# A three-block network: the order of the first loads, the store in four pieces, and where the weight remainders of the MLPs are formed

## The chip, the core and the metric

One core of a Trainium2 chip runs the whole program in one launch. TensorE (PE) multiplies matrices and loads its weights in a stream of its own (PEld); VectorE (DVE), ScalarE (ACT) and GpSimd (POOL) do the elementwise work; SyncE (SP) issues the DMAs. Each engine takes its instructions in the order of its own program, and the engines tell each other by semaphores. The metric is the device time of one execution in microseconds, lower is better. The kernel before takes 4020.56 us, the median of three runs (4020.33 to 4021.47).

## The reference

A sequence of 512 tokens of width 1024 goes through three blocks in fp32. The reference, cut to the parts that the change touches:

```python
def rmsnorm(x, w):
    y = xf * rsqrt(mean(xf * xf, axis=-1) + EPS)
    return y * w

def conv_glu(u, w_in, conv_w, conv_b, w_out):
    gate, val = split(u @ w_in, 2)
    return (silu(dwconv_centred(gate, conv_w, conv_b)) * val) @ w_out
...
x = x + hgrn2_mixer(rmsnorm(x, norm1[0]), ..., lb, ...)      # first block: gated linear attention (GLA)
x = x + conv_glu(rmsnorm(x, norm2[0]), ...)                  # its MLP: ffn0
x = x + mamba2_mixer(rmsnorm(x, norm1[1]), ...)              # a Mamba-2 mixer
x = x + conv_glu(rmsnorm(x, norm2[1]), ...)                  # its MLP: ffn1
...                                                          # second block: attentions, MLP ff2, per-layer embedding
...                                                          # third block: latent attention and a conformer convolution, MLP ffn3
```

The two later blocks scale and gate their norms and additions by modulation vectors, `silu(c) @ w_mod + b_mod`, of a conditioning vector `c`.

## The kernel before

**Activations.** x stays transposed in SBUF for the whole program, as 8 tiles of 128 features x 512 tokens (`x`). A norm squares the tiles on ACT (L300, `work<-x`, four buffers), adds the squares on DVE (L623), multiplies the sum by a matrix of 1/1024 on PE (L631), takes the root on ACT and DVE (L656, L659), and writes the normed tiles (L702).

**Matmuls.** Every fp32 operand is split into a rounded part and a remainder, `u_hi`, `u_lo` and `w_hi`, `w_lo`, and every product takes three matmuls: hi by hi, lo by hi, hi by lo (L534 to L536, L555 to L557, L575 to L577).

**Weights.** All weights come as 267 slots, most of them 128 x 2048 fp32 (1 MB), in the order in which PE uses them. SP loads slot s into `stage[s % 2]` once the split of slot s-2 is done. ACT rounds it into `w_hi[s % 3]` (L490) once PE is through with slot s-3. Then one engine forms `w_lo = stage - w_hi` (L509 to L514): DVE or POOL, as `by_vector(s)` says (L465). Before, DVE has slots 0 to 23 (the GLA) and those of the Mamba mixer from its third on, and POOL has all others, the MLPs' among them. ACT and the remainders run two slots ahead of PE (`LEAD`): at the place in DVE's program where PE starts slot s, `weights_vector` puts the remainder of slot s+2.

**The MLPs.** `ffn0`, `ffn1` and `ffn3` have 22 hidden tiles, one slot each, in groups of four, and `ff2` has 32, two to a slot. After a group's hidden tiles come two slots of output weights, and DVE adds the products to x (L717, L719). For a hidden tile of ffn0 and ffn1 DVE does a convolution of three taps (L1400, L1403, L1406), a product (L1410) and the remainder `ffn_h_lo` (L591). In ffn1 and ff2 DVE also forms the sums for the modulation vectors of the later blocks, `ffn_mod_sums` and `ff_mod_sums` (L1231, then L1234 seven times), which PE closes by small matmuls (L1247). They read `silu_c`, the activated conditioning vector.

**Start and end.** SP issues x, `vec` (all small vectors, and the 1/1024 of the norms), `cf` (constant matrices) and `levels` (masks), then slots 0 and 1. Every engine waits for all of the first four. ACT then forms `silu_c` and the exponentials of the GLA's lower bounds; DVE forms the bounds (L914 to L924), a reset mask (L925, L927) and the first three remainders; only then come the squares and their sums. At the end x is normed once more (L742, one tile after another), and SP stores it with one DMA of 2 MB after the last tile.

The order on each engine is the order in which the program's functions are written; no planner moves anything.

Of the kernel before, what the change touches and what calls it, by code (L numbers as in the profile page):

```python
# [17 lines left out]
P = 128  # L18
# [3 lines left out]
DT = D // P  # L22
# [292 lines left out]
class Kernel:  # L315
# [25 lines left out]
    def loaded(self):  # L341
        return self.sem("constants_loaded"), 4 * 16
# [122 lines left out]
def by_vector(K, s):  # L465
    dt, last = K.slot_of(("m_dt",)), K.slot_of(("m_out", GROUPS - 1))
    return s < 24 or dt + LEAD < s <= last
# [14 lines left out]
def weights_scalar(K, ac, key=None):  # L482
    last = LEAD if key is None else K.turn_of("ac", key) + LEAD
    for s in range(K.n_ahead["ac"], min(last + 1, len(K.plan))):
        K.n_ahead["ac"] = s + 1
        n, b, st = K.slot_size(s), s % N_SPLIT, s % N_STAGE
        ac.wait_ge(K.sem(f"stage{st}_filled"), 16 * (s // N_STAGE + 1))
        if s >= N_SPLIT:
            ac.wait_ge(*K.filled(K.told(("slot", s - N_SPLIT))))
        ac.activation(K.w_hi[:, b, 0:n], K.stage[:, st, 0:n], ACT.Copy).then_inc(*K.inc("weights_hi", s))  # L490
# [10 lines left out]
def weights_vector(K, ve, key=None):  # L501
    last = LEAD if key is None else K.turn_of("ve", key) + LEAD
# [161 lines left out]
def norm_scalar(K, ac, tag, X, tiles, ready, free, n=T, c0=0, shift=None, banks=None):  # L664

    squares_scalar(K, ac, tag, tiles, ready, n)
# [237 lines left out]
def gla_vector(K, ve):  # L904
# [7 lines left out]

    lg = K.column("lb", 0, 24).rearrange("p (r k) -> p r k", r=3)
# [10 lines left out]
    step(ts(lbs[:, 3, :], lbs[:, 2, :], -1.0, 1.0, MUL, ADD))  # L924
# [3 lines left out]
    weights_vector(K, ve)  # L928
    norm_vector(K, ve, "gla", K.U, x_tiles(K), lambda k: K.column("norm1", k))
# [130 lines left out]
def gla_scalar(K, ac):  # L1060
    G, act = K.gla, ac.activation
    ac.wait_ge(*K.at("gla_bounds", "in"))
    act(G["lbe"][:, :, :], G["lbe"][:, :, :], ACT.Exp).then_inc(*K.inc("gla_bounds_exp", "all"))
    weights_scalar(K, ac)
    norm_scalar(K, ac, "gla", K.U, x_tiles(K), lambda i: K.loaded(), None)

    def project(h):
# [243 lines left out]
def mlp_vector(K, ve, tag, n_tiles, per_slot, hidden, then, scale=None):  # L1311

    summed = ()
    for what, i, t0, n in mlp_steps(n_tiles):
        if what == "hidden":
            for t in range(t0, t0 + n, per_slot):
                for j in range(per_slot):
# [313 lines left out]
def mamba_vector(K, ve):  # L1631
# [36 lines left out]
    K.n_used["ve"] = K.slot_of(("m_dt",))  # L1668
# [1659 lines left out]
def tensor_program(K, pe):  # L3328
    pe.wait_ge(*K.loaded())
# [13 lines left out]
def vector_program(K, ve):  # L3343
    ve.wait_ge(*K.loaded())
# [30 lines left out]
def pool_program(K, po):  # L3375
    po.wait_ge(*K.loaded())
# [155 lines left out]
```

## Time and profile before

| | |
|---|---|
| median of three runs | 4020.56 us |
| the profiled execution, its own time | 4019.63 us |
| its span in the profile | 4018.3 us |
| granted clock of TensorE over it | 0.945 of full speed |
| PE busy | 3582.9 us (89%) |
| DVE busy | 2114.6 us (53%) |
| ACT busy | 1502.9 us (37%) |
| POOL busy | 1071.1 us (27%) |
| remainders on DVE | 54, 130.0 us |
| remainders on POOL | 213, 925.2 us |

The profile is of one execution, and 1.33 us of that execution's time lie outside its span. Busy shares are means over stages that have different limits: in the MLPs PE works almost without a gap, while at the start, at the norms and in the mixers it waits for the others. So each part of the change is read at its own place in the trace.

### The profile page before, as it was taken

What the parts mean: (1) busy time and instruction counts of PE and PEld (TensorE: products, weight loads), DVE (VectorE), ACT (ScalarE), POOL (GpSimd) and SP (SyncE); (2) the same over time, 40 slices, a digit from 0 to 9 for tenths busy, and PEclk for the clock granted to TensorE, in tenths of its full rate; (3) what the DMA queues carried; (4) which work ended last, traced back from release to release, by engine and by line L of the source; (5) the groups of instructions that cost most, each with busy time, mean ns of one, the idle gap of its engine ahead of it and who ended that gap; (6) DMA issues with size and microseconds to landing.
All of it is one profiled execution on the core that took longest, in us unless ns stands there. A gap on an engine that the chain in (4) does not pass through costs nothing.

```text
span 4018.3 us, 40661 instructions
## 1 busy us (share of the span) xinstructions
PE 3582.9 (89%) x16514; PEld 2865.5 (71%) x16514; DVE 2114.6 (53%) x3114; ACT 1502.9 (37%) x2132; POOL 1071.1 (27%) x331
## 2 busy tenths in 40 slices
PE   5888699996999988999799989998598888999998
PEld 4777578885777776888686867786385556777886
DVE  4777643237677766765565245543517984223113
ACT  3555432224666653222344232223422322333222
POOL 0000024431121222444223434333040011343442
PEclk9989799997999998999899999998798988999999
DMA  3111022222222222332210233322120001222221
GB/s 116 53 49 46 22 79 100 95 97 70 84 95 92 97 79 95 123 128 100 74 53 30 90 122 136 137 95 71 60 82 17 15 29 48 98 95 84 95 95 63
DMA packets 56377, 322.16 MB, mean 80 GB/s; under 512 B 5584, under 2 KB 7808, under 8 KB 21248
## 3 DMA queue, kind: packets, MB, share of 16 engines
q1 hardware_dynamic: 56192, 319.57, 22.3%
q8 instruction: 131, 2.15, 0.2%
q14 instruction: 54, 0.44, 0.0%
HBM read 315.22 MB, written 4.34 MB: 80 GB/s over the span
## 4 chain that ended last, share of the span: by engine, by line
PE 69%; DVE 18%; ACT 10%; issue 3%; DMA 0%; DVEq 0%; POOL 0%; SPq 0%; ACTq 0%
PE banks L534 10%; PE banks L536 10%; PE banks L535 10%; PE banks L555 9%; PE banks L556 9%; PE banks L557 9%; DVE c_acc L3015 3%; ACT m_EW L300 2%; ACT work L300 2%; DVE work L623 2%; ACT w_hi L300 1%; DVE ff_mod_sums L1234 1%; DVE w_lo L513 1%; ACT L295 1%; ACT gla_ex L300 1%
## 5 line engine op out<-in xcount | busy, mean ns | idle before, releaser
L513 POOL TENSOR_TENSOR w_lo<-stage,w_hi 128x2048 fp32r<-128x2048 f32 (+1 forms) x213 | 925.2, 4344 | 2374.4 <-ACT w_hi L300 2374.4
L555 PE MATMUL banks<-u_hi,w_hi 128*128 128x512 f32 x1712 | 676.8, 395 | 40.9 <-DVE u_lo L591 34.9
L300 ACT ACTIVATE w_hi<-stage 128x2048 fp32r<-128x2048 f32 (+2 forms) x267 | 485.3, 1819 | 513.7 <-PE banks L536 379.2
L556 PE MATMUL banks<-u_lo,w_hi 128*128 128x512 f32 x1712 | 672.4, 393 | 0.0
L557 PE MATMUL banks<-u_hi,w_lo 128*128 128x512 f32 x1712 | 671.7, 392 | 0.0
L534 PE MATMUL banks<-u_hi,w_hi 128*128 128x512 f32 (+1 forms) x1176 | 475.3, 404 | 9.3 <-DVE u_lo L591 6.5
L535 PE MATMUL banks<-u_lo,w_hi 128*128 128x512 f32 (+1 forms) x1176 | 464.3, 395 | 0.0
L536 PE MATMUL banks<-u_hi,w_lo 128*128 128x512 f32 (+1 forms) x1176 | 463.8, 394 | 0.0
L555 PEld LDWEIGHTS banks<-u_hi,w_hi 128*128 128x128 f32 x1712 | 325.1, 190 | 118.4 <-issue 51.1
L557 PEld LDWEIGHTS banks<-u_hi,w_lo 128*128 128x128 f32 x1712 | 324.7, 190 | 68.7
L556 PEld LDWEIGHTS banks<-u_lo,w_hi 128*128 128x128 f32 x1712 | 325.1, 190 | 67.6 <-issue 0.8
L717 DVE TENSOR_TENSOR x<-x,banks 128x512 f32<-128x512 f32 x240 | 160.1, 685 | 239.9 <-PE banks L536 211.1
L534 PEld LDWEIGHTS banks<-u_hi,w_hi 128*128 128x128 f32 (+1 forms) x1176 | 224.2, 191 | 67.0 <-issue 12.5
L536 PEld LDWEIGHTS banks<-u_hi,w_lo 128*128 128x128 f32 (+1 forms) x1176 | 223.1, 190 | 49.1 <-issue 0.8
L535 PEld LDWEIGHTS banks<-u_lo,w_hi 128*128 128x128 f32 (+1 forms) x1176 | 223.8, 190 | 46.1 <-issue 1.4
L536 PE MATMUL banks<-ffn_h_hi,w_lo 128*128 128x512 f32 x528 | 210.1, 398 | 0.0
L535 PE MATMUL banks<-ffn_h_lo,w_hi 128*128 128x512 f32 x528 | 208.5, 395 | 0.0
L534 PE MATMUL banks<-ffn_h_hi,w_hi 128*128 128x512 f32 x528 | 207.8, 393 | 0.0
L3015 DVE SCALAR_TENSOR_TENSOR c_acc<-c_conv,vec,c_acc 128x512 f32<-128x512 f32 x240 | 197.5, 823 | 7.1
L513 DVE TENSOR_TENSOR w_lo<-stage,w_hi 128x2048 fp32r<-128x2048 f32 x54 | 130.0, 2410 | 104.2 <-ACT w_hi L300 103.5
L295 ACT ACT_TABLE_LOAD x96 | 123.2, 1283 | 124.2 <-DVE gla_ex L990 30.5
L1959 POOL TENSOR_TENSOR m_decayed<-m_decayed,m_C 128x1024 f32<-128x1024 f32 x32 | 86.9, 2716 | 305.1 <-ACT m_decayed L300 305.1
(391 smaller groups left out, 5854.9 us busy)
## 6 DMA issues: line engine op xcount, KB each, us to landing
stage<-weights SPq DMA_DIRECT2D x247, 1024.0 KB, 4.8
m_decayed<-running_sums SPq DMA_DIRECT2D x32, 512.0 KB, 5.6
ff_mod_w<-mod_weights SPq DMA_DIRECT2D x13, 1024.0 KB, 6.5
ffn_mod_w<-mod_weights SPq DMA_DIRECT2D x11, 1024.0 KB, 6.9
stage<-weights SPq DMA_DIRECT2D x10, 256.0 KB, 3.1
stage<-weights SPq DMA_DIRECT2D x8, 288.0 KB, 3.1
x<-x_t SPq DMA_DIRECT2D x1, 2048.0 KB, 9.0
x_saved<-x SPq DMA_DIRECT2D x1, 2048.0 KB, 6.3
```

What stands on the lines that cost most here:

```text
L295: self.e.preload_act_table_set(table)
L300: return self.e.activation(out, in_, func, **more)
L513: q.e.tensor_tensor(K.w_lo[:, b, 0:n], K.stage[:, st, 0:n], K.w_hi[:, b, 0:n].bitcast(F32), SUB).then_inc(*K.inc(name, s))
L534: pe.e.matmul(dst, hi, X.hi[:, k, xs], start=k == 0, stop=False)
L535: pe.e.matmul(dst, hi, X.lo[:, k, xs], start=False, stop=False)
L536: m = pe.e.matmul(dst, lo, X.hi[:, k, xs], start=False, stop=k == w.kt - 1)
L555: pe.e.matmul(dst[j], hi, X.hi[:, k, :], start=k == 0, stop=False)
L556: pe.e.matmul(dst[j], hi, X.lo[:, k, :], start=False, stop=False)
L557: m = pe.e.matmul(dst[j], lo, X.hi[:, k, :], start=False, stop=k == w.kt - 1)
L717: m = ve.e.tensor_tensor(K.x[:, k, :], K.x[:, k, :], K.bank(key), ADD)
L1959: tt(ce, ce, C[:, :].rearrange("p (o t) -> p o t", o=1).to_broadcast([P, 2, T]), MUL).then_inc(*K.inc("m_decayed", n))
L3015: m = stt(out=a, in0=conv[:, t, i:i + T], scalar=K.column("w_dw", i * DT + t), in1=a, op0=MUL, op1=ADD)
```

## The change

The change has five parts, and the arithmetic stays the same.

- SP issues the first half of x, `vec`, the second half of x and the first two weight slots ahead of `cf` and `levels`. PE, DVE and ACT wait for `vec` at their start, the squares wait for their half of x, and only POOL, PE behind the first norm's sum, and DVE ahead of the lower bounds wait for `cf` and `levels`.
- In the GLA's start DVE and ACT do the squares and their sums first, then slot 0, then the norm, then slots 1 and 2, and the lower bounds last.
- `silu_c` is formed behind the GLA on ACT instead of at its start.
- The remainders of the MLPs go from POOL to DVE: slots 24 to 59 (ffn0 and the entry of the Mamba mixer), 90 to 122 (ffn1), 152 to 180 (ff2) and 237 to 266 (ffn3), 128 in all. `mlp_vector` puts them ahead of each hidden tile and, at the output steps, where a new slot begins.
- The result is stored by four DMAs of two tiles (512 KB) each.

```diff
 def by_vector(K, s):
-    dt, last = K.slot_of(("m_dt",)), K.slot_of(("m_out", GROUPS - 1))
-    return s < 24 or dt + LEAD < s <= last
+    return s < K.slot_of(("b2_w_k",)) or K.slot_of(("ff2", 0)) + LEAD < s < K.slot_of(("b2_pe",)) or s > K.slot_of(
+        ("ffn3", 0)) + LEAD
...
 def gla_tensor(K, pe):
     squares_tensor(K, pe, "gla", DT)
+    pe.wait_ge(*K.loaded("constants"))
...
 def gla_vector(K, ve):
+    for i in range(1, DT):
+        add_square(K, ve, "gla", i)
+    weights_vector(K, ve, last=0)
+    norm_vector(K, ve, "gla", K.U, x_tiles(K), lambda k: K.column("norm1", k), added=DT)
+    weights_vector(K, ve)
+    ve.wait_ge(*K.loaded("constants"))
     lg = K.column("lb", 0, 24).rearrange("p (r k) -> p r k", r=3)
...
-    weights_vector(K, ve)
-    norm_vector(K, ve, "gla", K.U, x_tiles(K), lambda k: K.column("norm1", k))
...
 def gla_scalar(K, ac):
+    squares_scalar(K, ac, "gla", x_tiles(K), lambda i: K.loaded("x_first" if i < 4 else "x_second"))
+    weights_scalar(K, ac, last=0)
+    norm_scalar(K, ac, "gla", K.U, x_tiles(K), None, None)
+    weights_scalar(K, ac)
     ac.wait_ge(*K.at("gla_bounds", "in"))
     act(G["lbe"][:, :, :], G["lbe"][:, :, :], ACT.Exp).then_inc(*K.inc("gla_bounds_exp", "all"))
-    weights_scalar(K, ac)
-    norm_scalar(K, ac, "gla", K.U, x_tiles(K), lambda i: K.loaded(), None)
...
             for t in range(t0, t0 + n, per_slot):
+                weights_vector(K, ve, (tag, t))
...
             for k in range(DT):
+                if k % (SLOT // n // P) == 0:
+                    weights_vector(K, ve, (tag + "_out", t0, k * P))
                 add_to_x(K, ve, k, (tag + "_out", i, k), scale)
...
 def scalar_program(K, ac):
-    ac.wait_ge(*K.loaded())
+    ac.wait_ge(*K.loaded("vectors"))
+    gla_scalar(K, ac)
     ac.activation(K.silu_c[:, :, :], K.column("c_c", 0, 16).rearrange("p (k o) -> p k o", k=DT), ACT.Silu).then_inc(
         *K.inc("silu_c", "all"))
-    gla_scalar(K, ac)
...
 def sync_program(K, sp):
-    for dst, src in ((K.x[:, :, :], K.ins["x_t"].rearrange("(k p) t -> p k t", p=P)), (K.vec[:, :], K.ins["vectors"]),
-                     (K.cf[:, :, :], K.ins["const_f"]), (K.levels[:, :, :], K.ins["const_levels"])):
+    x_t = K.ins["x_t"].rearrange("(k p) t -> p k t", p=P)
+    sp.e.dma_start(K.x[:, 0:4, :], x_t[:, 0:4, :]).then_inc(K.sem("x_first_loaded"), 16)
+    sp.e.dma_start(K.vec[:, :], K.ins["vectors"]).then_inc(K.sem("vectors_loaded"), 16)
+    sp.e.dma_start(K.x[:, 4:8, :], x_t[:, 4:8, :]).then_inc(K.sem("x_second_loaded"), 16)
+    weights_sync(K, sp)
+    for dst, src in ((K.cf[:, :, :], K.ins["const_f"]), (K.levels[:, :, :], K.ins["const_levels"])):
         sp.e.dma_start(dst, src).then_inc(K.sem("constants_loaded"), 16)
-    weights_sync(K, sp)
...
-    sp.wait_ge(*K.at("x_final", ("final3", DT - 1)))
-    sp.e.dma_start(K.out.rearrange("(k p) t -> p k t", p=P), K.x[:, :, :]).then_inc(K.sem("result_stored"), 16)
-    sp.e.wait_ge(K.sem("result_stored"), 16)
+    out = K.out.rearrange("(k p) t -> p k t", p=P)
+    for k in range(0, DT, 2):
+        sp.wait_ge(*K.at("x_final", ("final3", k + 1)))
+        sp.e.dma_start(out[:, k:k + 2, :], K.x[:, k:k + 2, :]).then_inc(K.sem("result_stored"), 16)
+    sp.e.wait_ge(K.sem("result_stored"), 4 * 16)
```

Where instructions move, the order on an engine shows it. The lines of the changed kernel are numbered a little higher: L513 becomes L516, L623 becomes L626, L717 becomes L722, L1234 becomes L1248.

First the start of DVE's program, before:

```order
L923 TENSOR_TENSOR gla_lbs<-gla_lbe,gla_lbs 128x8
L924 TENSOR_SCALAR gla_lbs<-gla_lbs 128x8
L925 MEMSET gla_reset 128x512
L927 MEMSET gla_reset 128x1 x4
L513 TENSOR_TENSOR w_lo<-stage,w_hi 128x2048 x3
L623 TENSOR_TENSOR work<-work 128x512 x7
L656 SCALAR_TENSOR_TENSOR work<-banks,work 128x512
```

and with the change:

```order
L626 TENSOR_TENSOR work<-work 128x512 x7
L516 TENSOR_TENSOR w_lo<-stage,w_hi 128x2048
L659 SCALAR_TENSOR_TENSOR work<-banks,work 128x512
L662 SCALAR_TENSOR_TENSOR work<-work 128x512
L707 SCALAR_TENSOR_TENSOR work<-x,vec,work 128x512 x2
```

The sums of the squares stand first now, with slot 0's remainder behind them; the other two remainders and the bounds follow after the norm.

Then the end of the GLA on DVE, where its last two output slots are added to x and the squares of ffn0's norm are summed, before:

```order
L513 TENSOR_TENSOR w_lo<-stage,w_hi 128x2048
L717 TENSOR_TENSOR x<-x,banks 128x512
L623 TENSOR_TENSOR work<-work 128x512
L717 TENSOR_TENSOR x<-x,banks 128x512
L623 TENSOR_TENSOR work<-work 128x512
L717 TENSOR_TENSOR x<-x,banks 128x512
L623 TENSOR_TENSOR work<-work 128x512
L717 TENSOR_TENSOR x<-x,banks 128x512
```

and with the change:

```order
L516 TENSOR_TENSOR w_lo<-stage,w_hi 128x2048
L722 TENSOR_TENSOR x<-x,banks 128x512
L626 TENSOR_TENSOR work<-work 128x512
L722 TENSOR_TENSOR x<-x,banks 128x512
L626 TENSOR_TENSOR work<-work 128x512
L516 TENSOR_TENSOR w_lo<-stage,w_hi 128x2048
L722 TENSOR_TENSOR x<-x,banks 128x512
L626 TENSOR_TENSOR work<-work 128x512
L722 TENSOR_TENSOR x<-x,banks 128x512
L626 TENSOR_TENSOR work<-work 128x512
L516 TENSOR_TENSOR w_lo<-stage,w_hi 128x2048
L722 TENSOR_TENSOR x<-x,banks 128x512
```

Slots 24 and 25, which POOL had, now stand among the sums.

At the same place on ACT, with the change:

```order
L300 ACTIVATE u_hi<-gla_o 128x512 x8
L300 ACTIVATE w_hi<-stage 128x2048 x4
L295 ACT_TABLE_LOAD
L300 ACTIVATE silu_c<-vec 128x16
L295 ACT_TABLE_LOAD
L300 ACTIVATE work<-x 128x512 x8
```

The three rows in the middle are new here: a load of the table for silu, `silu_c`, and the load of the table that the squares need. Before, the eight squares stood right behind the four `w_hi`.

Last a piece of ffn1 on DVE with the change, two hidden tiles with the modulation sums between them:

```order
L594 TENSOR_TENSOR ffn_h_lo<-ffn_a,ffn_h_hi 128x512
L1245 TENSOR_SCALAR ffn_mod_sums<-ffn_mod_w,silu_c 128x256
L1248 SCALAR_TENSOR_TENSOR ffn_mod_sums<-ffn_mod_w,silu_c,ffn_mod_sums 128x256 x7
L1245 TENSOR_SCALAR ffn_mod_sums<-ffn_mod_w,silu_c 128x256
L1248 SCALAR_TENSOR_TENSOR ffn_mod_sums<-ffn_mod_w,silu_c,ffn_mod_sums 128x256 x7
L516 TENSOR_TENSOR w_lo<-stage,w_hi 128x2048
L1419 TENSOR_SCALAR ffn_a<-banks,vec 128x512
L1422 SCALAR_TENSOR_TENSOR ffn_a<-banks,vec,ffn_a 128x511
L1425 SCALAR_TENSOR_TENSOR ffn_a<-banks,vec,ffn_a 128x511
L1429 TENSOR_TENSOR ffn_a<-ffn_a,banks 128x512
L594 TENSOR_TENSOR ffn_h_lo<-ffn_a,ffn_h_hi 128x512
L516 TENSOR_TENSOR w_lo<-stage,w_hi 128x2048
```

The rows `w_lo<-stage,w_hi` were not on this engine before; all else stands as it stood.

## Rows read from the trace of the kernel before

**Rows 1.** Windows, ffn1: length; busy of PE, PEld, DVE, ACT, POOL; clock, DMA, GB/s.

```profile
1600.00:1650.00 50.00, 50.00 (x230) 41.47 (x229) 42.81 (x60) 12.29 (x12) 18.46 (x4) 1.00 0.37 145
```

**Rows 2.** Timeline, the start: start us, us, engine, line, operation, count, [idle before <-releaser].

```profile
1.23 0.56 SPq L3391 DMA_DIRECT2D vec<-vectors  x1
...
13.25 1.28 ACT L295 ACT_TABLE_LOAD   x1 [13.25 <-DMA levels<-const_levels]
...
14.54 0.22 ACT L300 ACTIVATE silu_c<-vec 128x16 f32<-128x16 f32 x1
...
16.20 3.92 ACT L300 ACTIVATE w_hi<-stage 128x2048 fp32r<-128x2048 f32 x2
...
29.78 5.46 DVE L623 TENSOR_TENSOR work<-work 128x512 f32<-128x512 f32 x7
...
35.38 2.04 PE L631 MATMUL banks<-work,vec 128*128 128x512 f32 x2 [35.38 <-DVE work L623]
```

**Rows 3.** DMA issues: transfer, queue, count, KB each, us from issue to landing.

```profile
stage<-weights SPq DMA_DIRECT2D x247, 1024.0 KB, 4.8
...
stage<-weights SPq DMA_DIRECT2D x2, 512.0 KB, 3.5
...
vec<-vectors SPq DMA_DIRECT2D x1, 434.5 KB, 9.7
```

**Rows 4.** Timeline, the end of the GLA and the entry of ffn0.

```profile
534.56 4.61 POOL L513 TENSOR_TENSOR w_lo<-stage,w_hi 128x2048 fp32r<-128x2048 f32 x1 [6.21 <-ACT w_hi L300]
...
534.60 1.68 ACT L300 ACTIVATE work<-x 128x512 f32<-128x512 f32 x3
...
535.78 3.93 DVE L623 TENSOR_TENSOR work<-work 128x512 f32<-128x512 f32 x1 [14.14 <-ACT work L300]
...
546.76 2.05 PE L631 MATMUL banks<-work,vec 128*128 128x512 f32 x2 [3.41 <-DVE work L623]
```

**Rows 5.** Tile w_lo: line, engine, count: ns min/median/max, first and last start us.

```profile
L513 POOL TENSOR_TENSOR w_lo<-stage,w_hi x213: 1287/4604/5500, 523.8 to 3968.2; 128x2048 fp32r<-128x2048 f32 x98, 128x512 fp32r<-128x512 f32 x8, 128x1024 fp32r<-128x1024 f32 x1
...
L513 DVE TENSOR_TENSOR w_lo<-stage,w_hi x54: 2283/2292/4904, 18.5 to 1468.8; 128x2048 fp32r<-128x2048 f32 x54
```

**Rows 6.** Timeline, the entry of the Mamba mixer.

```profile
939.37 4.62 POOL L513 TENSOR_TENSOR w_lo<-stage,w_hi 128x2048 fp32r<-128x2048 f32 x1 [23.99 <-ACT w_hi L300]
...
941.24 4.90 DVE L513 TENSOR_TENSOR w_lo<-stage,w_hi 128x2048 fp32r<-128x2048 f32 x1 [3.11 <-ACT w_hi L300]
...
978.65 0.66 PE L1517 MATMUL banks<-cf,work 64*128 64x64 f32 x4 [17.78 <-DVE work L1706]
```

**Rows 7.** Timeline, MLP ffn1, two hidden tiles and their modulation sums.

```profile
1601.96 0.35 DVE L1231 TENSOR_SCALAR ffn_mod_sums<-ffn_mod_w,silu_c 128x256 f32<-128x256 f32 x1
...
1605.87 0.81 DVE L1400 TENSOR_SCALAR ffn_a<-banks,vec 128x512 f32<-128x512 f32 x1
...
1608.70 0.95 PE L1247 MATMUL banks<-cf,ffn_mod_sums 128*128 128x1 f32 x8
...
1610.94 0.81 DVE L1400 TENSOR_SCALAR ffn_a<-banks,vec 128x512 f32<-128x512 f32 x1
...
1631.40 0.95 PE L1247 MATMUL banks<-cf,ffn_mod_sums 128*128 128x1 f32 x8
```

**Rows 8.** Waits of PE, 2360 to 2780 us (ff2): us in total, times, longest.

```profile
PE banks L1247 <- DVE ff_mod_sums L1234: 7.6, 7, 2.0
```

**Rows 9.** Timeline, MLP ff2, one set of modulation sums beside POOL.

```profile
2469.73 7.83 DVE L1234 SCALAR_TENSOR_TENSOR ff_mod_sums<-ff_mod_w,silu_c,ff_mod_sums 128x256 f32<-128x256 f32 x7
...
2470.53 4.67 POOL L513 TENSOR_TENSOR w_lo<-stage,w_hi 128x2048 fp32r<-128x2048 f32 x1 [9.51 <-ACT w_hi L300]
```

**Rows 10.** Timeline, the end: the last tiles of x.

```profile
4005.49 5.39 DVE L742 SCALAR_TENSOR_TENSOR x<-x,vec,ffn_a 128x512 f32<-128x512 f32 x8
```

**Rows 11.** DMA issues, the store and another of 512 KB.

```profile
m_decayed<-running_sums SPq DMA_DIRECT2D x32, 512.0 KB, 5.6
...
out_t<-x SPq DMA_DIRECT2D x1, 2048.0 KB, 7.4
```

More of the change, by code:

```diff
@@ L339, in __init__, with loaded @@
         self.work = [work[:, i, :] for i in range(4)]
-    def loaded(self):
-        return self.sem("constants_loaded"), 4 * 16
+    def loaded(self, what):
+        return self.sem(what + "_loaded"), 2 * 16 if what == "constants" else 16
     def tensor(self, name, shape, dt=F32, scope=None):
@@ L479, in weights_sync, with weights_scalar @@
             K.sem(f"stage{s % N_STAGE}_filled"), 16)
-def weights_scalar(K, ac, key=None):
-    last = LEAD if key is None else K.turn_of("ac", key) + LEAD
+def weights_scalar(K, ac, key=None, last=LEAD):
+    if key is not None:
+        last = K.turn_of("ac", key) + LEAD
     for s in range(K.n_ahead["ac"], min(last + 1, len(K.plan))):
@@ L498, in weights_pool, with weights_vector @@
             weights_low(K, po, s)
-def weights_vector(K, ve, key=None):
-    last = LEAD if key is None else K.turn_of("ve", key) + LEAD
+def weights_vector(K, ve, key=None, last=LEAD):
+    if key is not None:
+        last = K.turn_of("ve", key) + LEAD
     for s in range(K.n_ahead["ve"], min(last + 1, len(K.plan))):
@@ L664, in norm_scalar @@
 def norm_scalar(K, ac, tag, X, tiles, ready, free, n=T, c0=0, shift=None, banks=None):
-    squares_scalar(K, ac, tag, tiles, ready, n)
+    if ready is not None:
+        squares_scalar(K, ac, tag, tiles, ready, n)
     root_scalar(K, ac, tag, n)
@@ L923, in gla_vector @@
     step(tt(lbs[:, 2, :], lbe[:, 0, :], lbs[:, 1, :], MUL))
-    step(ts(lbs[:, 3, :], lbs[:, 2, :], -1.0, 1.0, MUL, ADD))
+    ts(lbs[:, 3, :], lbs[:, 2, :], -1.0, 1.0, MUL, ADD).then_inc(*K.inc("gla_bounds", "out"))
+    ve.wait_ge(*K.at("gla_bounds", "out"))
     step(ve.e.memset(reset[:, :], 1.0))
@@ L1093, in logs @@
             ac.wait_ge(*K.emptied(("g" + d, h)))
+            ac.wait_ge(*K.at("gla_bounds", "out"))
             act(log, log, ACT.Ln, scale=lb1, bias=lb0).then_inc(*K.inc("gla_log", (d, h)))
@@ L1313, in mlp_vector @@
     summed = ()
+    if tag != "ffn0":
+        K.n_used["ve"] = K.slot_of((tag, 0))
     for what, i, t0, n in mlp_steps(n_tiles):
@@ L1666, in project @@
         yield
-    K.n_used["ve"] = K.slot_of(("m_dt",))
     weights_vector(K, ve, ("m_dt",))
@@ L3328, in tensor_program @@
 def tensor_program(K, pe):
-    pe.wait_ge(*K.loaded())
+    pe.wait_ge(*K.loaded("vectors"))
     gla_tensor(K, pe)
@@ L3343, in vector_program @@
 def vector_program(K, ve):
-    ve.wait_ge(*K.loaded())
+    ve.wait_ge(*K.loaded("vectors"))
     gla_vector(K, ve)
@@ L3375, in pool_program @@
 def pool_program(K, po):
-    po.wait_ge(*K.loaded())
+    po.wait_ge(*K.loaded("constants"))
     gla_pool(K, po)
```

## The prediction

> **What bounds the kernel now.** The windows by engine come first. In the middle of ffn1 PE is busy for all 50 of 50 us at full clock, with DVE at 42.81 and POOL at 18.46 [rows 1]: there a faster remainder can give nothing, and DVE has little room. So the change can only pay where PE waits, and the timeline of such places comes next. At the start PE's first matmul runs at 35.38: ACT waited until 13.25 for `levels`, which nothing early reads, and the sum of the squares began only at 29.78, behind three slots of weights [rows 2]. At the end of the GLA and at the Mamba entry DVE is held while POOL forms a remainder: an add takes 3.93 us instead of 5.46/7 = 0.78, and a DVE remainder 4.90 instead of 2.29 [rows 2, 4, 5, 6]. The waits of PE in ff2 have one more such row, 7.6 us for modulation sums [rows 8], and the timeline shows such sums at 7.83 beside a POOL remainder [rows 9]. Last, the store's issue and landing [rows 10, 11].
>
> **The start: -19.3 us.** `vec` landed 9.7 after its issue at 1.23, so at 10.9, with x's 2048 KB issued ahead of it: 2482 KB together [rows 2, 3]. Transfers of 512 and 1024 KB land after 3.5 and 4.8 [rows 3]: 1.3 for each 512 KB, and 2.2 that every transfer has. That leaves 7.5 us for 2482 KB. With half of x ahead it is 1458 KB, 4.4 us, and `vec` is there at 1.23 + 2.2 + 4.4 = 7.8; I take 8.0. Then 1.28 of table load, two squares at 1.68/3 each [rows 4], and the first add at about 10.5. Seven adds take 5.46, and PE starts 0.14 behind the last one, as before: 16.1 instead of 35.38 [rows 2]. The adds no longer wait for `w_lo`. The second half of x, at about the time when `vec` came before (10.9), is there before the fifth square wants it (11.3). Slot 0's rounding on ACT (3.92/2, to about 17) and its remainder on DVE (2.29, to about 19.3) lie beside PE's sum of squares (2.04) and ACT's root, so they may cost a few tenths. Behind that the norm runs as before, 19 us earlier. The remainders of slots 1 and 2 come after the norm while PE works on slot 0, and `cf`, `levels` and the bounds beside it. Without that cover the bounds would cost their 5.3 us (13.25 to 18.53, table load included). The bounds of this term: if `vec` still came only at 13.25, all of it would be 5.2 later, -14.1; if `vec` came with the 2.2 alone plus its own 434.5 KB it would be 3.1 earlier, but the squares want half of x too, so I allow -20.5.
>
> **The end of the GLA: +3.9.** `silu_c` goes onto ACT ahead of ffn0's squares, with one table load ahead of it and one behind: 1.28 + 0.22 + 1.28 = 2.8 us [rows 2]. The squares start at 537.4 instead of 534.60, and the first add, which needs two of them, ends near 539.1. Before, POOL's remainder held that add from 535.78 to 539.7 [rows 4]. So the tables cost nothing: they take the place of POOL's hold, 0.5 better. But the two remainders that POOL had here now stand on DVE between the additions, a chain without a gap up to PE's L631 at 546.76. They add 2 x 2.2 (2.29, less what neighbours overlap) [rows 5]. -0.5 + 4.4 = +3.9. Bounds: 0, if the chain has room that I don't see, and +7, if the tables delay the chain in full besides.
>
> A page of the Trainium skill speaks against this edit: "ScalarE: Activation LUTs", section "What ACT_TABLE_LOAD costs", gives a load of some 1.28 us and then a drain of some 1.38 us for every switch. The rows show 1.28 from the load's start at 13.25 and `silu_c` at 14.54 right behind it, with no drain between [rows 2]. By the page two switches would add 2 x 1.38 = 2.8 here, an estimate; by the row nothing.
>
> **The Mamba entry: -2.3.** POOL's remainder held DVE's from 941.24 to 946.1. On DVE alone the two take 2 x 2.29 from about 939.2, to 943.8 [rows 5, 6]. The chain behind is DVE's: PE's L1517 waits for it 17.78 us at 978.65. Bounds 0 to -3.
>
> **ffn0, ffn1, ffn3: 0.** 128 remainders leave POOL. In ffn1 DVE's work on a hidden tile takes 5.07 (1605.87 to 1610.94, waits included) and one modulation sum 3.91 (1601.96 to 1605.87) [rows 7]. Two tiles have two such sums, and now two remainders: 10.14 + 7.82 + 4.58 = 22.5, perhaps 24 with new waits. PE takes 22.70 for the same two (1608.70 to 1631.40), 10.88 for a slot without the 0.95 of L1247. DVE falls behind by up to 1.3 in a pair, and catches up at the output steps, where it has only eight additions of some 0.7 and two remainders, about 11, beside PE's two slots, 21.8. For a group of four that is 59 of 67 us. A remainder is formed two slots ahead; from one in a stage buffer to the next in it go a load (4.8), a rounding (3.92/2) and the remainder, 9 of 21.8 [rows 2, 3], so 12.8 are left for what stands ahead of it on DVE: at most a tile and two sums, 12.9. It fits, narrowly. ffn0 and ffn3 have no such sums. Bounds: nothing below, since PE has no gap to give back [rows 1]; above, +10, a us at each of the ten places in ffn1 where sums stand ahead.
>
> **ff2: -7.6.** There the sums are late because POOL's remainder (4.67) runs through them: 7.83 for what takes 3.9 less 0.3 in ffn1 [rows 7, 9]. Without it they are 4 us earlier, twice the longest wait of 2.0 [rows 8]. The remainder that DVE now has stands behind the sums, not ahead. What is late next would be the tile behind it, but each pair's products are read only at the output steps. Bounds -8 and 0.
>
> **The end: -3.8.** x's last tile ends at 4010.9 as before, and the store's 2048 KB landed 7.4 after their issue [rows 10, 11]. Now three pieces are under way or gone, and the last 512 KB are issued at that time. Such pieces land after 3.5 or 5.6, as two rows have it [rows 3, 11]. I take the nearer in kind, a plain contiguous transfer: 3.6. Bounds -1.8 and -3.9.
>
> Against the four pieces speaks the Trainium skill's "DMA: Bandwidth & Descriptors", section "Rules for kernel authors": transfers of 1 MiB or more for the best bandwidth. By that the pieces as a whole are slower; the trace agrees as to rate (512 KB in 3.5, 1024 KB in 4.8) [rows 3], but here the wait behind the last tile counts, and that is the last piece's alone.
>
> **Sum.** -19.3 + 3.9 - 2.3 + 0 - 7.6 - 3.8 = -29.1 against the profiled execution's own time, 4019.63: 3990.5. The median of the runs lies 0.93 above that execution, so I predict 3991. All terms at their worse ends but ffn1: -14.1 + 7 - 1.8 = -8.9, 4012; at their better ends -20.5 - 3 - 8 - 3.9 = -35.4, 3985. Both ends at once are unlikely, so this case's own range is 3984 to 3999.
>
> **Rivals.**
>
> 1. *The loads share the DMA engines, and `vec` comes no earlier than 13.25.* For it: seven transfers are under way at once now too, and slots 0 and 1 stand ahead of the constants. Against: x's and `vec`'s own landing before `levels`. 5.2 more: 3996.
>
> 2. *The MLPs' move gives nothing*: in ff2 the remainder on DVE takes the place of POOL's, and PE waits as long. For it: DVE is the engine that PE waits for there, and it gets more work. Against: the order has the sums first. 7.6 more: 3999. If the Mamba entry gave nothing as well, 4001.
>
> 3. *DVE becomes the bound of the MLPs: slower than before.* Place: the queue of DVE in ffn1, ahead of each remainder. For it: 42.81 of 50 us busy already, 12.9 wanted of 12.8. Price: DVE's 59 us for a group of four hold six remainders. At d us each they reach PE's 67 when 59 + 6 (d - 2.29) = 67, so at d = 3.6. At 4.9, the longest row on DVE [rows 5], it is 74.7: 7.7 for each of 5.5 groups, 42 us, so 4033. The gain of 29 is gone near d = 4.5. Against: the 4.90 was beside POOL, and POOL has nothing left to do in ffn1; the median is 2.29 [rows 5]. If d stays 2.29 and only the queue is late, at ten places by 1 us, it is 4001.
>
> 4. *The table switches cost on top of the chain*, by 2.8: 3994. By this the page on ScalarE would be borne out; the rows so far do not.
>
> 5. *More is gained*: 2 or 3 us in ffn0 and ffn3 at their ends, or the last piece in less than 3.5: 3986.
>
> 6. *Nothing of the start is gained*, since PE could still wait for slot 0 and its load: then -9.8, 4011. Against: slot 0 was already there at 16.20 when ACT began to round it [rows 2], and PE wants it only behind the norm.
>
> **How the numbers follow.** The forecast's case (with rivals 4 and 5, which lie in its range) 70%, rival 1 10%, rival 2 10%, rival 3 7% (4% of it above 4020, the rest about 4001 to 4012), rival 6 3%. The predicted time is 3991, and the range of eight in ten 3983 to 4001. Within 0.2%, 8 us, is what I call no change: 4012.5 to 4028.6. Above that lies 4%; within it 3%, from rivals 3 and 6 at their ends; below 93%.
>
> **What will show it.** The first L631 at about 16 and ACT's first table load at about 8. At the entry of ffn0 PE's L631 19.3 - 3.9 us earlier than 546.76, so near 531, with two `w_lo` among the additions. The Mamba entry's two remainders on DVE one behind the other at 2.3 each. No PE wait for `ff_mod_sums` in ff2. PE at 50 of 50 in the middle of ffn1; a wait for DVE's `w_lo` there would be rival 3. POOL's 213 remainders down to 85. The last store landing 3.5 behind its issue. The prediction is wrong if ffn1 grows by more than 10 us, or the first matmul comes after 21.

## The result, and the profile after

The changed kernel takes 3981.95 us (3981.74 to 3983.12, four runs) against 4020.44 us for the kernel before (4018.76 to 4021.47, four runs): a ratio of 0.9905, with a 95% interval of 0.9892 to 0.9918, or 38.5 us less. The forecast was 3991 with a range of 3983 to 4001. Its direction and its largest term were right, and its size was short by 9.

The same matmuls run in both programs in the same order, so the starts of one matmul in the two profiles tell what has been gained by then. A mark named "1100 us of before" is the matmul that starts at 1100 us in the profile of the kernel before. What a stretch gains is the difference of two such marks:

| stretch | predicted | measured | mark at its end, before and after |
|---|---|---|---|
| start, to the first norm's sum | -19.3 | -19.6 | first L631, 35.38 and 15.75 |
| GLA | 0 | +1.3 | last norm sums of the heads |
| end of the GLA | +3.9 | +4.0 | first matmul of ffn0 |
| ffn0 and the Mamba entry | -2.3 | -4.0 | 1100 us of before |
| ffn1 and the second block's attentions | 0 | +0.1 | start of ff2 |
| ff2 and the entry of what follows | -7.6 | -10.2 | 2775 us of before |
| latent attention of the third block | 0 | -4.1 | 3420 us of before |
| ffn3 and the last norm's sum | 0 | +0.5 | last L631, 4000.86 and 3968.76 |
| store | -3.8 | -4.4 | end of the span, 4018.3 and 3981.8 |

They add to -36.4, and the spans differ by 36.5. The other 2 us lie between executions: the profiled one of the kernel after (3983.12) is 1.2 above its median, while the profiled one of before was below its own.

The timeline of the start, after (columns as in [rows 2]), and the two transfers in the list of DMA issues that answer to [rows 3, 11]:

```profile
7.58 1.28 ACT L295 ACT_TABLE_LOAD   x1 [7.58 <-DMA vec<-vectors]
...
10.14 5.47 DVE L626 TENSOR_TENSOR work<-work 128x512 f32<-128x512 f32 x7 [10.14 <-ACT work L300]
...
13.79 1.89 ACT L300 ACTIVATE w_hi<-stage 128x2048 fp32r<-128x2048 f32 x1
15.71 2.29 DVE L516 TENSOR_TENSOR w_lo<-stage,w_hi 128x2048 fp32r<-128x2048 f32 x1
15.75 2.04 PE L634 MATMUL banks<-work,vec 128*128 128x512 f32 x2 [15.75 <-DVE work L626]
```

```profile
out_t<-x SPq DMA_DIRECT2D x4, 512.0 KB, 2.9
...
vec<-vectors SPq DMA_DIRECT2D x1, 434.5 KB, 6.3
```

`vec` lands 6.3 behind its issue instead of 9.7, everything behind it follows at the intervals of before, and slot 0's remainder stands beside PE's sum. The store's pieces land after 2.9.

The timeline of the end of the GLA, after, answers to [rows 4]:

```profile
516.28 1.28 ACT L295 ACT_TABLE_LOAD   x1
517.58 0.22 ACT L300 ACTIVATE silu_c<-vec 128x16 f32<-128x16 f32 x1
517.81 1.28 ACT L295 ACT_TABLE_LOAD   x1
519.11 1.68 ACT L300 ACTIVATE work<-x 128x512 f32<-128x512 f32 x3
520.29 0.69 DVE L626 TENSOR_TENSOR work<-work 128x512 f32<-128x512 f32 x1 [16.95 <-ACT work L300]
...
522.10 2.28 DVE L516 TENSOR_TENSOR w_lo<-stage,w_hi 128x2048 fp32r<-128x2048 f32 x1
...
526.70 2.28 DVE L516 TENSOR_TENSOR w_lo<-stage,w_hi 128x2048 fp32r<-128x2048 f32 x1
```

The add that POOL held for 3.93 takes 0.69, but it begins 2.8 later for the two table loads, and two remainders stand in the chain behind it. No drain is to be seen between a table load and the instruction behind it: each starts where the other ends.

The timeline of the Mamba entry, the last line of which is the start of DVE's chain there, before and then after, answers to [rows 6]:

```profile
946.06 0.73 DVE L1674 TENSOR_SCALAR work<-banks,vec 64x512 f32<-64x512 f32 x1
```

```profile
924.39 4.49 DVE L516 TENSOR_TENSOR w_lo<-stage,w_hi 128x2048 fp32r<-128x2048 f32 x2 [1.21 <-ACT w_hi L300]
928.80 0.74 DVE L1692 TENSOR_SCALAR work<-banks,vec 64x512 f32<-64x512 f32 x1
```

The two remainders stand one behind the other, 4.49 us together, where DVE's alone took 4.90 beside POOL.

The remainders of both engines, after, answer to [rows 5], and the window of ffn1 that holds the same work, to [rows 1]:

```profile
L516 DVE TENSOR_TENSOR w_lo<-stage,w_hi x182: 693/2292/3223, 15.7 to 3936.0; 128x2048 fp32r<-128x2048 f32 x181, 128x512 fp32r<-128x512 f32 x1
...
L516 POOL TENSOR_TENSOR w_lo<-stage,w_hi x85: 1286/4601/5512, 1886.3 to 3611.0; 128x2048 fp32r<-128x2048 f32 x66, 128x512 fp32r<-128x512 f32 x9, 128x576 fp32r<-128x576 f32 x8, 128x1024 fp32r<-128x1024 f32 x2
```

```profile
1581.00:1631.00 50.00, 50.00 (x229) 41.51 (x228) 40.58 (x64) 12.28 (x12) 0.00 (x0) 1.00 0.34 126
```

DVE now does some four more remainders in these 50 us and is busy for less of them, 40.58 after 42.81. Over the whole program DVE's remainders grew from 130.0 to 419.0 us, by 289, but its busy time only from 2114.6 to 2282.2, by 168. Most of the other 121 us, 102, are the modulation sums of ffn1 and ff2, which took longer in the kernel before, beside POOL's remainders.

PE's waits in ff2, after, where [rows 8] had 7.6 us for the modulation sums:

```profile
PE banks L537 <- DVE b_p_lo L594: 14.8, 1, 14.8
PE banks L634 <- DVE work L626: 6.3, 2, 3.4
PE banks L558 <- DVE u_lo L594: 5.8, 1, 5.8
```

That wait is gone; these three are those of before, to the tenth.

### The profile page after: what moved, and what is told of

Its sections match the earlier page's. It is cut to its first block, busy times and chain, and to the rows that moved or that the text cites. A ratio compares the mean times of both kernels' runs of the same rounds, so it can differ in the third digit from the quotient of the medians.

```text
span 3981.8 us, 40668 instructions
## 1 busy us (share of the span) xinstructions
PE 3574.8 (90%) x16514; PEld 2860.8 (72%) x16514; DVE 2282.2 (57%) x3242; ACT 1504.2 (38%) x2133; POOL 483.6 (12%) x203
## 4 chain that ended last, share of the span: by engine, by line
PE 71%; DVE 16%; ACT 10%; issue 3%; DVEq 0%; POOL 0%; DMA 0%; POOLq 0%; ACTq 0%; SPq 0%
PE banks L537 10%; PE banks L539 10%; PE banks L538 10%; PE banks L558 10%; PE banks L559 10%; PE banks L560 10%; DVE c_acc L3033 3%; ACT m_EW L300 2%; ACT work L300 2%; DVE work L626 1%; ACT w_hi L300 1%; ACT L295 1%; DVE w_lo L516 1%; ACT gla_ex L300 1%; PE banks L638 1%
## 5 line engine op out<-in xcount | busy, mean ns | idle before, releaser
L516 POOL TENSOR_TENSOR w_lo<-stage,w_hi 128x2048 fp32r<-128x2048 f32 (+1 forms) x85 | 336.9, 3964 | 1663.9 <-ACT w_hi L300 1663.9
L516 DVE TENSOR_TENSOR w_lo<-stage,w_hi 128x2048 fp32r<-128x2048 f32 (+1 forms) x182 | 419.0, 2303 | 204.3 <-ACT w_hi L300 203.5
L722 DVE TENSOR_TENSOR x<-x,banks 128x512 f32<-128x512 f32 x240 | 157.8, 682 | 162.7 <-PE banks L539 133.9
L300 ACT ACTIVATE ffn_a<-ffn_a 128x512 f32<-128x512 f32 x44 | 27.8, 632 | 349.2 <-DVE ffn_a L1425 349.2
```

Source lines behind the costliest of these rows:

```text
L300: return self.e.activation(out, in_, func, **more)
L516: q.e.tensor_tensor(K.w_lo[:, b, 0:n], K.stage[:, st, 0:n], K.w_hi[:, b, 0:n].bitcast(F32), SUB).then_inc(*K.inc(name, s))
L722: m = ve.e.tensor_tensor(K.x[:, k, :], K.x[:, k, :], K.bank(key), ADD)
```

## The experiments

**The three parts, each alone.** `start_only` is the changed kernel with the old `by_vector`, without the calls of `weights_vector` in `mlp_vector`, and with one store. `mlp_only` is the kernel before with the new `by_vector` and those calls. `store_only` is the kernel before with the four stores.

```diff
 # start_only, against the changed kernel
-                weights_vector(K, ve, (tag, t))
...
-    return s < K.slot_of(("b2_w_k",)) or ...
+    dt, last = K.slot_of(("m_dt",)), K.slot_of(("m_out", GROUPS - 1))
+    return s < 24 or dt + LEAD < s <= last
 # store_only, against the kernel before
-    sp.e.dma_start(K.out.rearrange("(k p) t -> p k t", p=P), K.x[:, :, :])
+    for k in range(0, DT, 2):
+        sp.wait_ge(*K.at("x_final", ("final3", k + 1)))
+        sp.e.dma_start(out[:, k:k + 2, :], K.x[:, k:k + 2, :])
```

> Only the start of the change: loads, waits and order of the first norm, silu_c behind the GLA; the MLPs' remainders stay on POOL and the store stays one DMA. Theory (the terms are independent and add): the first L631 at 15.8, some 18.3 us ahead of the kernel before through the whole program, because at the end of the GLA POOL's remainder holds the first add to 539 as before and the two table loads lie beside it; 4002 us. Rival: the table loads cost there by themselves, +2.8, 4005. On the 4 us that the changed kernel gained in the latent attention: if they come from where low clock happens to fall when the stage begins at another time, this kernel may show another length there too; if they belong to the MLPs' remainders, it shows the length of the kernel before.

> Only the MLPs' remainders on DVE. Theory, by what the changed kernel showed: +1.1 at the GLA's end (two remainders of 2.2 on DVE, less POOL's hold of 3.3, with no table loads there), -0.4 and -3.4 around the Mamba entry, 0 in ffn1, -10.2 in ff2: 4007.5. By the sizes of the prediction: +1.1 - 2.3 - 7.6, 4011.6. Rival that the latent attention's 4 us belong to this part: 4003.5 and that stage shorter by 4 here.

> Only the store in four pieces. Theory: nothing moves before the last norm, the last piece lands 2.9 behind its issue instead of 7.4, so 4.4 less: 4016. By the size of the prediction 4016.8. Rival (more bytes per transfer move faster, so pieces cannot be quicker): 4020 or more. The latent attention has the length of the kernel before if its clock depends on when the stage begins.

Against the kernel before at 4019.74 on the same chip they took 4000.57 (ratio 0.9953, 0.9938 to 0.9968), 4007.57 (0.9971, 0.9959 to 0.9982) and 4015.89 (0.9990, 0.9981 to 1.0000): 19.2, 12.2 and 3.9 less, 35.2 together, against 38.5 for the whole change. The end of the GLA costs +0.0 in `start_only`, +1.2 in `mlp_only` and +4.0 where both are: POOL's hold hides the table loads, the remainders take the hold away, and 2.8 us of table loads come out. `start_only`'s timeline shows the cover, POOL's row over both loads and the add ending at 521.3:

```profile
516.12 4.61 POOL L516 TENSOR_TENSOR w_lo<-stage,w_hi 128x2048 fp32r<-128x2048 f32 x1 [6.21 <-ACT w_hi L300]
516.14 1.28 ACT L295 ACT_TABLE_LOAD   x1
517.44 0.22 ACT L300 ACTIVATE silu_c<-vec 128x16 f32<-128x16 f32 x1
517.67 1.28 ACT L295 ACT_TABLE_LOAD   x1
518.97 1.67 ACT L300 ACTIVATE work<-x 128x512 f32<-128x512 f32 x3
520.15 1.14 DVE L626 TENSOR_TENSOR work<-work 128x512 f32<-128x512 f32 x1 [16.95 <-ACT work L300]
```

`mlp_only` has -10.1 in ff2, where the changed kernel has -10.2, -4.4 in ffn0 and around the Mamba entry (-4.0), and 0 in ffn1. None of the three has the 4.1 of the latent attention: 0.5 to 0.6 less in each. In `store_only`, where nothing in the GLA differs from before, the GLA alone was 1.0 longer, and two profiles of one program further down, `low_early` and `low_again`, have -0.6 and +1.8 there, so the +1.3 is no effect of the change that these runs could tell.

**The start, taken apart.** `loads_only` has the new loads and waits with the old order of the program, `order_only` the new order with the old loads and one wait for all.

```diff
 # order_only, against start_only
     def loaded(self, what):
-        return self.sem(what + "_loaded"), 2 * 16 if what == "constants" else 16
+        return self.sem("constants_loaded"), 4 * 16
... (and sync_program issues the loads as before)
```

> Only the order of the loads and the split waits; DVE and ACT keep the order of before, with three slots' rounding and remainders and the bounds ahead of the squares. Theory (the order of the program was the larger part of the start): slot 0 is rounded from about 13.6 instead of 16.2, and slot 2's load, on which the squares still wait, follows that, so L631 at about 32.8: 2.6 less, 4018. Rival 1 (what counts is when vec lands): 5.7 less, 4015. Rival 2 (the loads alone bring the start): 4001.

> Of the start only the new order of the program on DVE and ACT; the loads are issued as before and every engine waits for all four, and the MLPs' remainders and the store are as before. Theory: ACT begins at 13.25 with a table load, and the first L631 comes at 13.25 + 1.28 + 1.3 + 5.5 + 0.1 = 21.4, 14.0 earlier than 35.38; 4006. With the loads alone bringing 3.5 the two are not a sum of shares of 19.6 (14.0 + 3.5 = 17.5): together they bring 2 more, since the loads' lead is cut by the weights' chain when the order is the old one. Rival (the two are independent, 19.6 - 3.5): 16.1 earlier, 4004.

The first sum on PE came at 31.91 and 21.61, so 3.5 and 13.8 earlier, and the times were 4016.75 (0.9993, 0.9983 to 1.0002, so the time alone does not tell the first from no change) and 4007.55 (0.9968, 0.9955 to 0.9981; before at 4019.46). In `loads_only` ACT is free at 10.63, yet the squares begin at 23.96, behind slot 2's load:

```profile
7.59 1.28 ACT L295 ACT_TABLE_LOAD   x1 [7.59 <-DMA vec<-vectors]
...
12.95 1.91 ACT L300 ACTIVATE w_hi<-stage 128x2048 fp32r<-128x2048 f32 x1 [2.31 <-DMA stage<-weights]
...
22.15 1.91 ACT L300 ACTIVATE w_hi<-stage 128x2048 fp32r<-128x2048 f32 x1 [4.79 <-DMA stage<-weights]
23.96 2.17 ACT L300 ACTIVATE work<-x 128x512 f32<-128x512 f32 x4
```

3.5 and 13.8 are 17.3, and both together gave 19.6. The order is the larger part, and it must be there before `vec`'s lead of 5.7 counts in full.

**The end of the GLA.** `silu_later` forms `silu_c` behind ffn0, where ACT has the table; `low_early` puts the two remainders ahead of the sums; `both` has both.

```diff
 # silu_later
     gla_scalar(K, ac)
+    glu_scalar(K, ac, 0, "gla", ...)
     ac.activation(K.silu_c[:, :, :], ..., ACT.Silu)...
-    glu_scalar(K, ac, 0, "gla", ...)
 # low_early
             add_to_x(K, ve, k, ("gout", k))
-            if k >= 2:
+            if k == 3:
+                weights_vector(K, ve, last=K.slot_of(("gla_out", 768)) + LEAD)
+                add_square(K, ve, "ffn0", 1)
+                add_square(K, ve, "ffn0", 2)
+            if k > 3:
                 add_square(K, ve, "ffn0", k - 1)
```

> The changed kernel with silu_c formed on ACT behind ffn0, where the table for silu is loaded anyway. Theory (with POOL's hold gone the two table loads are what the GLA's end waits for: 2.8 of the 3.9 lost there): the squares of ffn0's norm start at 516.3 instead of 519.1, and PE's L634 at ffn0's entry comes 2.8 earlier, near 529.6. Rival (the prediction's: the table loads cost nothing, the two remainders all of it): 0 there. The whole 3979 by the theory and 3982 by the rival, each 4 more if the latent attention goes back to its length of before.

> The changed kernel with the remainders of slots 24 and 25 ahead of the sums of squares on DVE, at a time when it waits for the squares. Theory: both are done at 518.5, the first add runs at 520.3 as now, and the chain is shorter by 4.4 until it meets PE's last products for x, so L634 comes near 528.3 instead of 532.4: -4.1. Rival (the remainders are not what the chain waits for): 0. The whole 3978 by the theory, 4 more if the latent attention goes back to its length of before.

> Both: silu_c behind ffn0 and the two remainders ahead of the sums. Theory: PE's last products for x, at 525.1, bound the chain from then on, so L634 at 528.2 to 528.4, no better than the remainders' move alone brings: -4.2, and 3978 in all, 3982 if the latent attention goes back to its length of before. Rival (the two terms add): -6.9, 3975.

From the GLA's last marks to ffn0's first matmuls the three gained 2.8, 4.5 and 4.5 on the changed kernel's +4.0, so both theories held, and the two do not add. The times were 3980.75, 3978.99 and 3979.14, before at 4021.20. `silu_later` was profiled with the latent attention at the length of before, the other two with it 4 shorter. In `low_early` the second remainder is done at 516.20, before ACT's squares, and the chain meets PE's last products at 522.11:

```profile
513.91 2.29 DVE L516 TENSOR_TENSOR w_lo<-stage,w_hi 128x2048 fp32r<-128x2048 f32 x1 [8.59 <-ACT w_hi L300]
...
517.99 1.49 DVE L626 TENSOR_TENSOR work<-work 128x512 f32<-128x512 f32 x2 [1.78 <-ACT work L300]
...
522.11 0.69 DVE L722 TENSOR_TENSOR x<-x,banks 128x512 f32<-128x512 f32 x1 [0.23 <-PE banks L560]
...
525.64 2.05 PE L634 MATMUL banks<-work,vec 128*128 128x512 f32 x2 [2.89 <-DVE work L626]
```

**The MLPs.** `ff2_pool` and `ffn1_pool` give one MLP's remainders back to POOL; `ffn1_double` forms each of ffn1's twice on DVE.

```diff
 # ffn1_double
     q.wait_ge(*K.at("weights_hi", s))
+    if K.slot_of(("ffn1", 0)) + LEAD <= s < K.slot_of(("b2_w_k",)):
+        q.e.tensor_tensor(K.w_lo[:, b, 0:n], K.stage[:, st, 0:n], K.w_hi[:, b, 0:n].bitcast(F32), SUB)...
+        ... (a wait for the first of the two)
```

> The changed kernel with ff2's remainders back on POOL. Theory (POOL's remainder holds the modulation sums, and PE's short waits for them are all of ff2's gain): PE waits for ff_mod_sums 7 times again, the stage is longer by 9.3 and its end by 1.0 more: 3992. Rival (the wait rows of before are the whole cost): +7.6, 3989.6.

> The changed kernel with ffn1's remainders back on POOL. Theory (PE has no gap there, so the engine of the remainders does not matter): the stage is as long as before and with the change, 0 +- 0.3, though DVE is busier, 42.8 instead of 40.6 of 50 us in its middle, because POOL holds its sums; 3982, or 3978 to 3986 as the latent attention falls. Rival (DVE was close to the bound, and the change took it away from it): longer by some us.

> The changed kernel with each of ffn1's remainders formed twice on DVE, 4.6 instead of 2.3 us, for the prediction's rival in which DVE becomes the bound. By the prediction's price, 59 + 6 x 2.29 = 72.7 of 67 us in a group of four: 5.7 in each of 5.5 groups, 31 us, 4013. By the busy time that the changed kernel shows (40.58 of 50, so 54.4 of 67) it is 68.1 of 67: about 1 a group, 6 in all, 3988, with PE waits for DVE's w_lo in ffn1. If DVE has more room than either says: 0, 3982.

`ff2_pool` lost all of ff2's gain: its mark at 2775 us of before shows the same -17.7 as that at the stage's start, where the changed kernel goes from -18.2 to -28.5. It took 3996.58, 14.6 more than the changed kernel: 10.8 in its profile up to that mark, and 4.1 in the latent attention, which the expected 3992 left out. PE's waits came back:

```profile
PE banks L1260 <- DVE ff_mod_sums L1247: 7.5, 7, 2.0
```

So 7.5 us of wait rows are worth 10.2. One stop shows why, first before, then the same place after:

```profile
2476.23 0.39 PE L557 MATMUL banks<-u_hi,w_lo 128*128 128x512 f32 x1
2477.71 0.58 PE L1247 MATMUL banks<-cf,ff_mod_sums 128*128 128x1 f32 x4 [1.09 <-DVE ff_mod_sums L1234]
2478.15 0.48 PE L534 MATMUL banks<-ff_h_hi,w_hi 128*128 128x512 f32 x1
```

```profile
2454.10 0.39 PE L560 MATMUL banks<-u_hi,w_lo 128*128 128x512 f32 x1
2454.33 0.50 PE L1261 MATMUL banks<-cf,ff_mod_sums 128*128 128x1 f32 x4
2454.69 0.48 PE L537 MATMUL banks<-ff_h_hi,w_hi 128*128 128x512 f32 x1
```

Before, PE's last matmul ahead of L1247 started at 2476.23 and L1247 at 2477.71, with 1.09 called idle. The idle time is counted from the matmul's modelled end, 0.39 behind its start, while in a full stream they start 0.23 apart: 0.16 more. The next matmul follows L1247 after 0.44, and after 0.36 in the changed kernel: 0.08 more. That makes 1.33, and at each of the last four stops the changed kernel gained 1.34; at the first it gained 2.2 and at the next two 0.8 each. The seven stops together make 9.3, and the norm behind ff2 comes another 1.0 earlier, for which no run has the cause.

`ffn1_pool` is as long in ffn1 as the changed kernel, 0.0, with DVE busy for 42.77 of 50 us in its middle. It took 3986.79, and 3.5 of its 4.8 more lie in the latent attention. `ffn1_double` took 4009.69: ffn1 was 21.4 longer, more than the busy time had said (6) and less than the prediction's price (31). The window and PE's waits in it:

```profile
1581.00:1631.00 50.00, 42.25 (x185) 34.67 (x184) 42.11 (x58) 10.46 (x10) 0.00 (x0) 0.93 0.26 98
```

```profile
PE banks L541 <- DVE w_lo L520: 7.0, 3, 4.1
PE banks L562 <- DVE w_lo L520: 6.0, 2, 3.5
```

PE waits for `w_lo` as the rival had it, with DVE busy for only 42.11 of 50. That the queue on DVE and the load behind it set the time before DVE is full is the rival's reading; no run took the two apart. The granted clock was 0.93 in the window, where it was 1.00 without the stops: behind the stops of 3.5 and 4.1 the next matmuls start 0.43 apart instead of 0.23, 3.3 of the 21.4 in all. The two wait rows make 13.0 more, and one wait for modulation sums 1.8.

**The latent attention's 4 us.** `start_late` is the changed kernel with 16 needless memsets at DVE's start; `changed_again` and `changed_look` are the changed kernel, `before_look` the kernel before, and `low_again` is `low_early`, all unedited.

```diff
 # start_late
+    for _ in range(16):
+        step(ve.e.memset(reset[:, :], 1.0))
     for i in range(1, DT):
         add_square(K, ve, "gla", i)
```

> The changed kernel with 16 needless memsets of the reset mask ahead of the first add on DVE, 8.0 us less 2.5 in which DVE waits anyway, so that all behind starts some 5.6 later: 3987.6 if nothing else moves. It is there for the latent attention. Theory (its 4 us hang on when it begins, since low clock falls otherwise in it): its length may differ from the changed kernel's by up to 4 us either way, with other stretches of low clock between 3260 and 3400. Rival (they belong to what the change does): the stage's length is that of the changed kernel within 0.3.

> The changed kernel once more, unedited, for the 4 us in the latent attention. If its length there is the kernel's own (its first profile and three more runs agreed within 1.4 us): 3981 to 3983 in every run, and the stage 4 shorter than before in this profile too. If it falls anew in each execution: runs near 3982 and near 3986, and a profile that may show the length of before.

> The changed kernel with the remainders of slots 24 and 25 ahead of the sums, once more, on the same chip as the changed kernel. Theory: 4.5 less at the entry of ffn0, so 3978 where the latent attention is short and 3982 where it is long, against 3982 and 3986 of the changed kernel; its five earlier values (3977 to 3984) hold both.

> The changed kernel, unedited, a further profile. Its latent attention 4 shorter than before (the kernel's own) or not (by execution).

> The kernel before, unedited, a second profile. If lengths of the latent attention fall by execution alone, it may be 4 shorter here; if by the kernel, it has the length of its first profile. All of its runs so far lie between 4018.4 and 4023.5, with none near 4015, so the latter is likelier.

`start_late` began 7.8 later, not 5.6 (each memset waits for the one before, 0.66 apart), took 3994.98, and its profile had the latent attention at the length of before, though it has every part of the change. That execution took 3998.88, and the other three 3994.2 to 3995.4. The changed kernel's time plus 7.8 is 3989.8, so these may have had the long stage too; in the profiled one the stages behind it were another 2.8 longer than in the changed kernel. `changed_again` took 3982.88 (before 4020.50 on that chip; ratio 0.9909, 0.9894 to 0.9924): its profile and three of its four runs agree with the changed kernel's, and the fourth is 3987.35. `changed_look` is short too (3982.93), `before_look` long (4019.61). `low_early` was profiled at 3977.41 with the stage short, and `low_again`, the same program, at 3983.79 with it long. So one program can show either length, and the program shifts the odds: long in both profiles of the kernel before and in the first ones of ten of the twelve edited programs, short in all three of the changed kernel. The windows of the stage show what differs, first before, then after, then `low_early` and `low_again`:

```profile
3150.00:3420.00 270.00, 235.47 (x1031) 160.17 (x1030) 184.61 (x302) 77.80 (x197) 35.17 (x13) 0.89 0.09 33
```

```profile
3121.60:3391.60 270.00, 233.54 (x1051) 159.25 (x1050) 185.07 (x302) 78.36 (x198) 38.49 (x13) 0.91 0.09 33
```

```profile
3116.00:3386.00 270.00, 233.52 (x1050) 159.25 (x1049) 185.00 (x302) 78.27 (x198) 38.48 (x13) 0.91 0.10 33
```

```profile
3118.70:3388.70 270.00, 233.07 (x1032) 159.54 (x1031) 184.84 (x302) 77.79 (x197) 35.35 (x13) 0.89 0.09 33
```

In the same 270 us after PE gets through 20 more matmuls, at a granted clock of 0.91 of full speed instead of 0.89, and the two profiles of one program differ in the same way, 0.91 and 0.89. Such a clock is a mean of stretches at the two levels, 1.2 and 2.4 GHz. From the mark at 2775 to that at 3420 the trace has 143.4 us of the clock at the lower level in the kernel before and 129.7 in the changed one; all five profiles with the short stage have 129.7, and those with the long one 139.9 to 154.7. What decides it in an execution stays open.

## Why the prediction was short

**The start: right**, -19.3 against -19.6, and its steps too: `vec` at 7.6 (8.0 predicted), the sum at 15.75 (16.1), slot 0's remainder hidden. The bound of -14.1 for a late `vec` is what `order_only` measured, -13.8.

**The end of the GLA: right**, +3.9 against +4.0. That the table loads take the place of POOL's hold holds as a sum; `silu_later` shows that the tables cost 2.8 once the hold is gone, and `mlp_only`, where two remainders of 2.2 cost only 1.2 in all, that the hold was worth some 3.2 where no tables stand beside it. The drain behind each table load, as the Trainium skill has it ("ScalarE: Activation LUTs", "What ACT_TABLE_LOAD costs"), would have made it 2.8 more, by the prediction's estimate from its figure; the trace does not agree, with `silu_c` starting 1.30 behind the start of a load of 1.28.

**The Mamba entry: -2.3 against -4.0 with ffn0's end.** DVE's chain came 2.3 earlier, as worked out: its L1674 at 946.06 stands at 928.80 in the changed kernel, 17.3 earlier where ffn0's end was 15.0 earlier. Not in the sum were 0.6 in ffn0 and at its end, which the prediction had taken for nothing, and about 1.1 in the mixer behind its entry. There PE waits as long as before at all other places, and the granted clock from L1517's place to the mark at 1100 is 0.92 instead of 0.90: again less time at the lower level, with no run made for it.

**ffn1: right**, 0. DVE had more room than the prediction gave it, since it left out that POOL's remainders stretched DVE's sums there too, so part of this hit is luck; but a remainder of 4.6 made the stage 21 longer, so the rival's place was real, and its price of 5.7 for each group was 3.9.

**ff2: the term of the sum that was mis-sized**, -7.6 against -10.2. The prediction took the wait rows as the whole cost and -8 as its bound. A stop of PE costs more than its idle row, and the norm behind the stage was taken for unchanged.

**The latent attention: the step that failed.** The sum held PE's waits alone and put every other stage at nothing without a reason; this stage moved by 4.1 with no edit in it, at a granted clock of 0.91 instead of 0.89. That and the 2 us between a profiled execution and the median make up most of the 9 that the forecast was short, ff2 and the Mamba entry the rest, less the GLA's 1.3. The median lies 1 below the range's end of 3983, so it would have stood inside without the 4.1, but also without ff2's 2.6: the largest of several terms failed, not the only one. The range ended at 3983 because it was built from the bounds of the edits alone, and held no term for what an execution can do by itself.

**The end: -3.8 against -4.4**, pieces of 512 KB landing in 2.9, under either row from which it was bounded.

## What to carry to other kernels

An engine that shares work with another can be freed by giving it more: 289 us of remainders on DVE cost 168 us of busy time, since most of the other 121 had been its own work, held up by POOL. Two delays at one place are a maximum, not a sum, and taking one away brings out the other: look for the cover of everything that seems free, and undo both at once; here moving two remainders ahead of the sums, where DVE waits anyway, gives a version at 3979.65 against 3982.88 for the changed kernel on the same chip (without the longest of each one's four runs, 3983.79 with the long latent attention in its profile and 3987.35, which has no profile, 3978.4 to 3979.8 against 3982.2 to 3983.1). Work out a stop of PE from the starts of its matmuls on both sides, not from the idle time alone.

## What the runs showed of the hardware that was not expected

The same program, `low_early`, ran at 3977.41 and at 3983.79 with 4.1 of the difference in the latent attention, where 129.7 and 139.9 us of TensorE's clock were at its lower level, and 2.4 in the GLA. And DVE's own fp32 instructions on two tensors in SBUF, the modulation sums, took 740 ns in the mean of 133 in ffn1 while POOL formed remainders there, 485 ns without it, and 740 again when `ffn1_pool` gave them back:

```profile
L1234 DVE SCALAR_TENSOR_TENSOR ffn_mod_sums<-ffn_mod_w,silu_c,ffn_mod_sums 128x256 f32<-128x256 f32 x133 | 98.5, 740 | 4.7
L1248 DVE SCALAR_TENSOR_TENSOR ffn_mod_sums<-ffn_mod_w,silu_c,ffn_mod_sums 128x256 f32<-128x256 f32 x133 | 64.5, 485 | 4.8
L1250 DVE SCALAR_TENSOR_TENSOR ffn_mod_sums<-ffn_mod_w,silu_c,ffn_mod_sums 128x256 f32<-128x256 f32 x133 | 98.5, 740 | 4.7
```

The Trainium skill's "SBUF — State Buffer", section "Who interferes with whom", has it that a DVE instruction with two inputs in SBUF and a GpSimd one that reads SBUF exclude each other, the later waiting for the whole of the earlier; the single rows agree (an add of 3.93 instead of 0.69, which ends 0.54 behind POOL's row, [rows 4]).
